# Scale vector first, and the latents' bias added late, three blocks at a time, in an eight-core decoder layer

## The chip, the cores and the metric

The kernel runs on all eight cores of one Trainium2 chip. No core talks to another: each computes the output of two of the sixteen blocks of 128 tokens. The metric is the device time of the slowest core in microseconds. Engines are named as in the profile: PE is TensorE (PEld its weight loads), DVE VectorE, ACT ScalarE, POOL GpSimd, SP the engine that issues most transfers.

## The reference, cut to what matters

One layer: a modulated norm, then attention on low-rank latents beside a convolution module, then a gated feed-forward part. What the change touches is the beginning:

```python
mod = (c_act @ w_ada + b_ada)[:, None, :]
sh1, sc1, gt1, sh2, sc2, gt2 = jnp.split(mod, N_MOD, axis=-1)
h = rms_norm(x, g_mix) * (1 + sc1) + sh1
proj = h @ w_in                       # latents: the first 384 + 256 + 32 columns
q = (rms_norm(q_lat, g_q) @ w_uq)
k_rope = apply_rope(k_rope, cos, sin)
kv = (rms_norm(kv_lat, g_kv) @ w_ukv)
```

With a1 = (1 + sc1) * g_mix, the latents of a token are rstd * (x @ (a1 * w)) + sh1 @ w. The second term is the same row of 672 numbers for all tokens: the bias. The scale a1 is needed before any weight can be used, the bias only before the latents' own norm. All is float32; a product on PE is made of three passes of split operands (high and low parts), which ACT (high) and DVE or POOL (low) prepare.

## The kernel before, in words

The program is three stages, each a block of five hand-ordered engine programs with a barrier after it: `latents` (L105), `attend` (L638) and `mix`. The change is in `latents`. The engines there meet by semaphores alone; each engine's order is the order of the code.

**Modulation.** SP loads sixteen slices of `w_ada` of 512 KB into a ring of four (`load_ada`, L202); slice n + 4 waits for product n. DVE multiplies and accumulates eight slices for the shift (`products(0)`, L536), then eight for the scale (`products(1)`). PE sums over partitions (`mod_sums`, L410), DVE adds `b_ada` (`added`, L549). From the shift ACT forms `bprod` (L312) and PE the bias row (`bias_sums`, L481) in two banks of PSUM, which ACT later copies to SBUF. From the scale DVE forms a1 (L608); then ACT and DVE split the scaled latent weights into high and low parts, eight slices (L383, L614). The sine and cosine tables (`rotation`, L517) are DVE work between these.

**The loop.** Sixteen blocks of x are loaded in three buffers (`load_x`, L211). In its iteration b each engine does:
- ACT: the root for rstd of block b (L391), the high part and the squares of x for block b + 2 (L324, L329), the statistics of the latents of block b - 1 (`lat_stats`), the high part of the transposed latents of block b - 3 (`turn_high`), from iteration 9 on one of seven up-projection weights (`up_high`).
- POOL: the low part of x of block b + 2 (L254), the rotation of the key part of block b - 1 (`rope`).
- PE: 24 matmuls of block b (L438; blocks 0 and 8, the core's own, have 24 more for the queries, L442), the sum of squares of block b + 1 (L425), the transposes of block b - 2 (`turn`, L446) through two PSUM banks in turn: the transposes of unit u wait until DVE has taken unit u - 2 (L451). A unit is a block's key-value latents or an own block's query latents.
- DVE: block b - 1 out of PSUM, times rstd plus bias (`rest_of`, L563), rstd of block b (L622), the reduction of the squares of block b + 1 (L597), the normalisation of block b - 1 (L575), the low part of the transposes of block b - 3 (`turn_low`, L583, L586), from iteration 9 on an up weight's low part (L634).

After block 15 PE projects the own queries (`own_queries`, L464) and does the last transposes. SP issues the two up weights' transfers (1152 and 1024 KB) right behind the load of x for block 5 (L229 to L236), once the bias and the split weights are done, since they lie where `w_ada` and `w_lat` lay. x of block 6 is issued behind them. The stage after starts with PE's L924.

Of the kernel before, what the change touches and what calls it, by code (L numbers as in the profile page):

```python
# [56 lines left out]
LATW = KVL + ROPE  # L57
WLAT = QL + LATW
# [46 lines left out]
def latents(nc, w, k, places):  # L105
# [4 lines left out]
    wlat_at = sb.at  # L110
# [4 lines left out]
    rows = Places(nc, "latents_rows", wlat_at, sb.at)  # L115
    mask_rows = [(rows(f"{n}_raw", [SLOTS, 2 * SEQ]), rows(f"{n}_hi", [SLOTS, 2 * SEQ], F32R)) for n in ("key", "qry")]
# [31 lines left out]
    early = Places(nc, "latents_early", k.uk_at, k.prob_at)  # L148
    ang, turns = early("ang", [P, BLOCKS * ROPE]), early("turns", [P, BLOCKS * ROPE])
    bprod = early("bprod", [P, 2, WLAT])  # L150
# [4 lines left out]
    B_SS = (3, B_BIAS)  # L155
    PARTS = (SH1, SC1)
# [4 lines left out]
    UP_BLOCK = 9  # L161
# [11 lines left out]

    with ExitStack() as ctx:
        def sem(name):
# [7 lines left out]
        (cleared, consts_set, eye_set, c_ready, mod_step, mod_summed, mod_added, a1_done, bias_prod, bias_done,  # L183
         bias_moved) = (
            sem(n) for n in "cleared consts_set eye_set c_ready mod_step mod_summed mod_added a1_done bias_prod "
            "bias_done bias_moved".split())
        (wl_hi, wl_lo, x_hi, x_sq, x_red, x_lo, ss_done, std_done, rstd_done, kv_done, lat_done) = (
            sem(n) for n in
            "wl_hi wl_lo x_hi x_sq x_red x_lo ss_done std_done rstd_done kv_done lat_done".split())
# [4 lines left out]
        rows_loaded, rows_set, rows_stored = (sem(n) for n in "rows_loaded rows_set rows_stored".split())  # L194

        with nc.Block() as block:

            @block.sync
            def _(sp):
# [39 lines left out]
            def _(pool):  # L239
# [18 lines left out]
                def rope(b):  # L258

                    t = lat[:, b % 3, KVL:LATW]  # L260
                    half = ROPE // 2
                    pool.wait_ge(lat_done, squared[b])
# [17 lines left out]
                for b in range(BLOCKS + 1):  # L280
                    if b + 2 < BLOCKS:
                        x_low(b + 2)
                    if b:
                        rope(b - 1)

            @block.scalar
            def _(act):
# [15 lines left out]
                act.dma_start(k.kr_dram[ROPE:].rearrange("p a t -> p (a t)"), mask_rows[0][1][:, :].bitcast(F32))\  # L303
                    .then_inc(rows_stored, 16)
                act.dma_start(k.qrows_dram, mask_rows[1][1][:, :].bitcast(F32)).then_inc(rows_stored, 16)

                act.wait_ge(mod_added, 1)
                for f in range(DT):
                    act.wait_ge(wlat_loaded[f // 2], 16)
                    if f >= 2:  # L310
                        act.wait_ge(bias_done, f - 1)
                    act.activation(bprod[:, f % 2], wraw[:, f], ACT.Identity,  # L312
                                   scale=k.mod[:, SH1 * DT + f:SH1 * DT + f + 1]).then_inc(bias_prod, 1)
# [17 lines left out]
                def lat_stats(unit):  # L331

                    kind, i = UNITS[unit]
                    src, width = (lat[:, i % 3, 0:KVL], KVL) if kind == "kv" else (qlat[:, i, :], QL)
                    act.wait_ge(lat_done, unit + 1)
# [32 lines left out]
                def up_high(n):  # L368

                    raw_, split, gain = ups[n]  # L370
                    if n == 0:
                        act.wait_ge(up_loaded, 32)
                        act.wait_ge(trig_done, 2)
                    act.activation(split[0], raw_, ACT.Identity, scale=gain).then_inc(up_hi, 1)

                act.wait_ge(rows_stored, 32)
                for b in range(2):
                    x_high(b)
                    x_square(b)
# [5 lines left out]
                act.wait_ge(bias_done, DT)  # L385
                act.activation(bias[:, 0:QL], ps[:, B_BIAS, 0:QL], ACT.Copy).then_inc(bias_moved, 1)
                act.activation(bias[:, QL:], ps[:, B_BIAS + 1, 0:LATW], ACT.Copy).then_inc(bias_moved, 1)
                for b in range(BLOCKS + 3):
                    if b < BLOCKS:
                        act.wait_ge(ss_done, b + 1)  # L390
                        act.activation(std[:, b:b + 1], ps[:, B_SS[b % 2], b:b + 1], ACT.Sqrt, bias=k.eps[:, :],  # L391
                                       scale=1.0 / D).then_inc(std_done, 1)
                    if b + 2 < BLOCKS:
                        x_high(b + 2)
                        x_square(b + 2)
                    if 1 <= b <= BLOCKS:
                        for unit in units_of[b - 1]:
                            lat_stats(unit)
                    if b >= 3:
                        for unit in units_of[b - 3]:  # L400
                            turn_high(unit)
                        if (b - 3) % 4 == 3:
                            store_kr(b - 3)
# [5 lines left out]
            def _(pe):  # L409
# [8 lines left out]
                def sum_squares(b):  # L418
                    pe.wait_ge(x_red, b + 1)
                    if b == 1:  # L420

                        pe.wait_ge(bias_moved, 2)
                    if b >= 2:
# [1374 lines left out]
```

## Time and profile before

| | us |
|---|---|
| median of 3 runs | 682.57 |
| lowest and highest run | 677.17, 684.12 |
| the profiled execution | 675.8 |
| its span on core 0, the slowest | 674.0 |
| PE busy | 585.8 (87%) |
| DVE busy | 370.7 (55%) |
| ACT busy | 358.8 (53%) |
| POOL busy | 404.3 (60%) |

The profiled execution is 6.8 us below the median of the runs. The page's line of PE in 40 slices of 16.9 us shows where PE is least busy:

```profile
PE   0348989989888899887899999986999999999993
PEclk9986989989998999997699999987999999999998
DMA  7982843001233332300466752398376756565611
```

Each digit is a tenth. PE does nothing in the first slice, little in the second and third, and the granted clock is below full in the third and fourth. `latents` is the first nine slices.

### The profile page before, as it was taken

Reading aid. Unit: us, or ns where it says so; the run is one execution under the profiler, and the core shown is the slowest. Engines: PE = TensorE matmul, PEld = TensorE weight load, DVE = VectorE, ACT = ScalarE, POOL = GpSimd, SP = SyncE. Lnnn points to the kernel's source line nnn. Section 1 sums busy time; section 2 is a strip of 40 time slices with the busy share of each in tenths; the row PEclk is TensorE's granted clock in tenths of the full one; section 3 lists DMA queues with packets and bytes.
Section 4 is the critical chain, followed back from the end, with each engine's and each line's share of the span. In section 5 each row is a group of like instructions: output and inputs, shape, how many; then the busy total and the mean of one; then the engine's idle time right before and its main releaser. Section 6 shows DMA issues by size and latency. Waiting matters only on the chain.

```text
span 674.0 us, 10830 instructions; the slowest of 8 cores (663.0 to 674.0 us)
## 1 busy us (share of the span) xinstructions
PE 585.8 (87%) x4074; PEld 546.1 (81%) x4074; DVE 370.7 (55%) x680; ACT 358.8 (53%) x630; POOL 404.3 (60%) x282
## 2 busy tenths in 40 slices
PE   0348989989888899887899999986999999999993
PEld 0338988878677677776799999975999999999993
DVE  2658896955778878865299984836122222110003
ACT  3348776744665656778444436536444444434431
POOL 0004784510078778225497885857689999877871
PEclk9986989989998999997699999987999999999998
DMA  7982843001233332300466752398376756565611
GB/s 206 276 281 72 257 134 101 2 20 53 76 89 100 96 108 81 139 1 1 160 214 212 261 186 94 100 292 295 104 244 216 252 186 192 177 179 165 175 53 62
DMA packets 34404, 99.67 MB, mean 148 GB/s; under 512 B 3904, under 2 KB 4928, under 8 KB 33856
## 3 DMA queue, kind: packets, MB, share of 16 engines
q1 hardware_dynamic: 32432, 95.22, 45.6%
q10 hardware_dynamic: 1920, 3.76, 1.7%
q8 instruction: 32, 0.52, 0.3%
q14 instruction: 20, 0.16, 0.1%
HBM read 97.33 MB, written 1.64 MB: 147 GB/s over the span
## 4 chain that ended last, share of the span: by engine, by line
PE 35%; DVE 11%; DMA 2%; ACT 1%; issue 1%; DVEq 0%; SPq 0%; ACTq 0%
PE ps L1389 34%; DVE ps L1520 7%; PE ps L1375 1%; DMA kept_rest_raw<-in_w_out 1%; DMA kept_rest_raw<-in_w_glu 1%; DVE kept_attn_attn L1525 1%; DVE mix_final_final L1640 0%; DVE mix_macc_macc L1480 0%; DVE kept_a L1527 0%; DVE mix_gate L1603 0%; ACT kept_rest_wt L1283 0%; DVE ps L1516 0%; DVE mix_nrm L1635 0%; DVE mix_nrm L1592 0%; DVE mix_h_h L1598 0%
## 5 line engine op out<-in xcount | busy, mean ns | idle before, releaser
L1267 POOL TENSOR_TENSOR kept_ring_wt<-kept_rest_raw,kept_ring_wt 128x1024 fp32r<-128x1024 f32 (+1 forms) x47 | 111.3, 2369 | 37.1 <-ACT kept_ring_wt L1283 37.1
L1389 PE MATMUL ps<-mix_h_h,kept_ring_wt 128*128 128x256 f32 x792 | 97.6, 283 | 6.5 <-DVE mix_h_h L1598 6.5
L1389 PEld LDWEIGHTS ps<-mix_h_h,kept_ring_wt 128*128 128x128 f32 x792 | 96.2, 191 | 7.1 <-issue 6.2
L1283 ACT ACTIVATE kept_ring_wt<-kept_rest_raw 128x1024 fp32r<-128x1024 f32 (+1 forms) x47 | 49.0, 1042 | 78.0 <-PE ps L1389 64.3
L1267 POOL TENSOR_TENSOR kept_ring_wt<-kept_ring_raw,kept_ring_wt 128x1024 fp32r<-128x1024 f32 (+1 forms) x32 | 77.3, 2418 | 17.3 <-ACT kept_ring_wt L1283 17.2
L254 POOL TENSOR_TENSOR latents_xs<-latents_xraw,latents_xs 128x1024 fp32r<-128x1024 f32 x16 | 38.5, 2407 | 76.6 <-ACT latents_xs L324 76.5
L1620 DVE TENSOR_TENSOR ps<-ps,mix_over_act_out 128x256 f32<-128x256 f32 x22 | 9.5, 432 | 98.9 <-PE ps L1389 94.1
L438 PE MATMUL ps<-latents_wlat,latents_xs 128*128 128x288 f32 x384 | 61.1, 312 | 1.8 <-DVE latents_wlat L614 1.8
L1389 PE MATMUL ps<-kept_own_h,kept_ring_wt 128*128 128x256 f32 (+1 forms) x432 | 58.6, 297 | 1.8 <-PEq L735 1.8
L1389 PEld LDWEIGHTS ps<-kept_own_h,kept_ring_wt 128*128 128x128 f32 x432 | 57.9, 193 | 2.2 <-issue 2.2
L438 PEld LDWEIGHTS ps<-latents_wlat,latents_xs 128*128 128x128 f32 x384 | 57.0, 201 | 2.0 <-issue 1.8
L1283 ACT ACTIVATE kept_ring_wt<-kept_ring_raw 128x1024 fp32r<-128x1024 f32 (+1 forms) x32 | 33.4, 1047 | 44.0 <-PE ps L1389 39.8
L1267 POOL TENSOR_TENSOR kept_rest_wt<-kept_rest_raw,kept_rest_wt 128x1024 fp32r<-128x1024 f32 (+1 forms) x17 | 43.2, 2540 | 11.0 <-ACT kept_rest_wt L1283 11.0
L1389 PE MATMUL ps<-mix_hid_hid,kept_ring_wt 128*128 128x256 f32 x396 | 49.3, 282 | 0.0
L1389 PEld LDWEIGHTS ps<-mix_hid_hid,kept_ring_wt 128*128 128x128 f32 x396 | 47.7, 188 | 0.3
L1520 DVE SCALAR_TENSOR_TENSOR ps<-mix_u,kept_wdw,ps 128x256 f32<-128x256 f32 x116 | 45.8, 475 | 0.0
L951 PE MATMUL ps<-attend_key_key,kept_qry 98*128 98x512 f32 x144 | 41.9, 421 | 2.5 <-ACT attend_prob_prob L820 2.5
L820 ACT ACTIVATE attend_prob_prob<-ps,attend_small_ntop 128x1024 f32<-128x1024 f32 x24 | 26.8, 1116 | 23.8 <-DVE attend_small_ntop L1049 23.8
L975 PEld LDWEIGHTS ps<-attend_pt_pt,kept_val_val 128*128 128x128 f32 x192 | 28.2, 206 | 13.0 <-DVE attend_pt_pt L1016 11.2
L975 PE MATMUL ps<-attend_pt_pt,kept_val_val 128*128 128x256 f32 x192 | 30.9, 307 | 8.0 <-DVE attend_pt_pt L1016 8.0
L769 POOL TENSOR_TENSOR attend_ada_wada<-attend_ada_wada,kept_c_act 128x512 f32<-128x512 f32 x28 | 29.3, 1047 | 13.5 <-DMA attend_ada_wada<-in_w_ada 13.5
L771 POOL TENSOR_TENSOR attend_ada_macc<-attend_ada_macc,attend_ada_wada 128x512 f32<-128x512 f32 x28 | 35.9, 1281 | 2.2
(223 smaller groups left out, 1245.8 us busy)
## 6 DMA issues: line engine op xcount, KB each, us to landing
kept_rest_raw<-in_w_gu SPq DMA_DIRECT2D x26, 512.0 KB, 4.7
kept_ring_raw<-in_w_gu SPq DMA_DIRECT2D x18, 512.0 KB, 4.8
latents_keys_wada<-in_w_ada SPq DMA_DIRECT2D x16, 512.0 KB, 8.0
latents_xraw<-in_x SPq DMA_DIRECT2D x16, 512.0 KB, 4.1
attend_ada_wada<-in_w_ada SPq DMA_DIRECT2D x32, 256.0 KB, 2.8
mix_wada_wada<-in_w_ada SPq DMA_DIRECT2D x16, 512.0 KB, 7.1
kept_rest_raw<-in_w_gate SPq DMA_DIRECT2D x10, 512.0 KB, 4.6
kept_rest_raw<-in_w_down SPq DMA_DIRECT2D x9, 512.0 KB, 4.6
```

The costliest lines, as they stand in the source:

```text
L254: pool.tensor_tensor(xs[:, b % XBUFS, 1], xraw[:, b % XBUFS], xs[:, b % XBUFS, 0].bitcast(F32), ALU.subtract)\
L438: ins = pe.matmul(ps[:, B_KV + b % 2, 0:LATW], xs[:, b % XBUFS, m, f, :], wlat[:, s, f, QL:], start=(f == 0 and s == m == 0), stop=(f == D ...
L769: pool.tensor_tensor(src, src, scale, ALU.mult).then_inc(ada_step, 1)
L771: pool.tensor_tensor(macc[:, q % 2, :], macc[:, q % 2, :], src, ALU.add).then_inc(ada_step, 1)
L820: act.activation(prob[:, g % 3, :], ps[:, b:b + 2, :].rearrange("p a t -> p (a t)"), ACT.Exp, bias=ntop[:, n:n + 1], scale=SCALE, accum_ou ...
L951: ins = pe.matmul(out, k.qry[0:KROWS, h, m, s, :], key[0:KROWS, h % KBUFS, n, c * BANK:(c + 1) * BANK], start=(m == n == 0), stop=(m == 1 ...
L975: ins = pe.matmul(ps[:, B_OUT, 0:2 * P], val[:, h // 2, place + 4 * c + j, h % 2, :], pt[:, c, j].rearrange("p a t -> p (a t)"), start=(be ...
L1267: pool.tensor_tensor(wt[j % WT][:, 1, 0:tiles], raw[j % RAW][:, 0:tiles], wt[j % WT][:, 0, 0:tiles].bitcast(F32), ALU.subtract).then_inc(w ...
L1283: act.activation(wt[j % WT][:, 0, 0:tiles], raw[j % RAW][:, 0:tiles], ACT.Copy).then_inc(w_hi, 1)
L1389: ins = pe.matmul(out_, wt[j % WT][:, s, f], moving(n, m), start=(first and n == 0 and s == m == 0), stop=(last and n == len(tiles) - 1 an ...
L1520: ins = dve.scalar_tensor_tensor(dst, src, scale, acc, ALU.mult, ALU.add)
L1620: dve.tensor_tensor(staged(t), ps[:, bank_of("up", 2 * t + 1), 0:TOK], act_out[:, t % 2, 0:TOK], ALU.mult).then_inc(dve_taken, 1)
```

## The change

- The scale is computed first (`PARTS = (SC1, SH1)`), the shift second. DVE does both parts of `rotation` before the first product. The shift's products are spread over loop iterations 0 to 6 (one each, two in iteration 6), accumulated in PSUM.
- SP loads x of block 0 ahead of the latent weights, and interleaves x of blocks 3 to 7 with the slices 9 to 13 of `w_ada`.
- Blocks 0 to 7 leave PSUM without bias. Blocks 0 to 10 each have a row of SBUF of their own (`early`), the later ones share three as before. PE's `mod_sums(1)` comes after block 7. In iteration 8 ACT spreads the shift over 128 columns (`sh1b`) and PE forms the bias from it and the raw weights after block 8 and the sum of squares of block 9. ACT copies it in iteration 9.
- What follows the rows out of PSUM (`shift`, statistics, rotation, normalisation, and later transposes) is done three blocks per iteration: blocks 0 to 2 in iteration 9, 3 to 5 in 10, 6 to 8 in 11, 9 to 11 in 12, then one. PE transposes them one iteration later, ACT and DVE take the transposes two iterations later.
- The up weights' transfers stand behind x of block 10, still waiting for the bias; their splitting starts in iteration 12.
- The sum of squares has one bank; it waits for the root before. The mask rows are moved as 128 partitions of 64 elements. In iteration 0 PE's sum of squares of block 0 comes after block 0.

```diff
-    PARTS = (SH1, SC1)
+    PARTS = (SC1, SH1)
...
-    UP_BLOCK = 9
+    UP_BLOCK = 12
+
+    POST = (9, 9, 9, 10, 10, 10, 11, 11, 11, 12, 12, 12, 13, 14, 15, 16)
+    posts = [[b for b in range(BLOCKS) if POST[b] == i] for i in range(BLOCKS + 3)]
+    MODS = (1, 1, 1, 1, 1, 1, 2)
...
                 for n in range(DT):
                     load_ada(n)
+                load_x(0)
                 for i in range(DT // 2):
                     two = slice(2 * i, 2 * i + 2)
                     sp.dma_start(wraw[:, two], w["w_lat"][:, two]).then_inc(wlat_loaded[i], 16)
-                for n in range(DT, 2 * DT):
-                    load_ada(n)
-
-                sp.wait_ge(rows_stored, 32)
-                for b in range(BLOCKS):
+                load_x(1)
+                load_x(2)
+                load_ada(DT)
+                for i in range(1, 6):
+                    load_x(i + 2)
+                    load_ada(DT + i)
+                load_ada(DT + 6)
+                load_ada(DT + 7)
+                for b in range(8, BLOCKS):
                     load_x(b)
-                    if b == 5:
+                    if b == 10:
 
                         sp.wait_ge(mod_step, 2 * DT)
                         sp.wait_ge(bias_done, DT)
...
+                if b == EARLY:        # ScalarE, EARLY = 8
+                    act.wait_ge(mod_added, 2)
+                    for f in range(DT):
+                        act.activation(sh1b[:, f], k.ones[:, :], ACT.Identity, scale=...)
+                if b == EARLY + 1:
+                    act.wait_ge(bias_done, DT)
...
                     if b + 2 < BLOCKS:
                         x_high(b + 2)
                         x_square(b + 2)
-                    if 1 <= b <= BLOCKS:
-                        for unit in units_of[b - 1]:
+                    for i in posts[b]:
+                        for unit in units_of[i]:
                             lat_stats(unit)
-                    if b >= 3:
-                        for unit in units_of[b - 3]:
+                    for i in posts[b - 2] if b >= 2 else ():
+                        for unit in units_of[i]:
                             turn_high(unit)
...
                 for b in range(BLOCKS + 2):          # TensorE
                     if b < BLOCKS:
                         block_latents(b)
+                    if b == 0:
+                        sum_squares(0)
+                    if b == EARLY - 1:
+                        mod_sums(1)
                     if b + 1 < BLOCKS:
                         sum_squares(b + 1)
+                    if b == EARLY:
+                        bias_sums()
                     if b == BLOCKS:
                         own_queries()
-                    if b >= 2:
-                        for unit in units_of[b - 2]:
+                    for i in posts[b - 1] if b else ():
+                        for unit in units_of[i]:
                             turn(unit)
...
+                def shift(unit):                      # VectorE
+                    kind, i = UNITS[unit]
+                    at, bank, width = (row(i), B_BIAS + 1, LATW) if kind == "kv" else (qlat[:, i, :], B_BIAS, QL)
+                    dve.wait_ge(taken, unit + 1)
+                    dve.tensor_tensor(at, ps[:, bank, 0:width], at, ALU.add).then_inc(biased, 1)
...
                 for b in range(BLOCKS + 3):
+                    if b == EARLY:
+                        added(1)
                     if 1 <= b <= BLOCKS:
                         rest_of(b - 1)
...
+                    for _ in range(MODS[b] if b < len(MODS) else 0):
+                        product(mods)
+                        mods += 1
+                    for i in posts[b]:
+                        for unit in units_of[i]:
+                            if i < EARLY:
+                                shift(unit)
+                    for i in posts[b]:
+                        for unit in units_of[i]:
                             normalize(unit)
-                    if b >= 3:
-                        for unit in units_of[b - 3]:
+                    for i in posts[b - 2] if b >= 2 else ():
+                        for unit in units_of[i]:
                             turn_low(unit)
```

## Rows read from the trace of the kernel before

**Rows 1.** The cores view: span and mean granted clock of the profiled core.

```profile
core 0: 674.0 us, clock 0.945
```

**Rows 2.** The waits, 0 to 180 us: total, times, longest.

```profile
PE ps L414 <- DVE latents_macc_macc L546: 34.4, 2, 25.8
```

**Rows 3.** The windows view: span, busy per engine, clock, DMA share, GB/s.

```profile
66.40:105.20 38.80, 36.08 (x260) 35.42 (x258) 30.56 (x57) 26.47 (x65) 26.79 (x41) 0.96 0.62 184
...
105.20:133.30 28.10, 25.43 (x181) 24.12 (x178) 26.14 (x50) 22.36 (x55) 17.51 (x29) 0.94 0.14 43
```

**Rows 4.** The timeline, 0 to 110 us: start, us, engine, line, operation, count.

```profile
24.42 1.28 DVE L546 SCALAR_TENSOR_TENSOR latents_macc_macc<-latents_keys_wada,kept_c_act,latents_macc_macc 128x1024 f32<-128x1024 f32 x1 [3.80 <-DMA latents_keys_wada<-in_w_ada]
...
25.85 3.54 PE L414 MATMUL ps<-kept_ones,latents_macc_macc 128*128 128x1 f32 x16 [25.85 <-DVE latents_macc_macc L546]
...
29.70 2.14 DVE L531 SCALAR_TENSOR_TENSOR latents_early_ang<-latents_early_turns,latents_early_ang 128x512 f32<-128x512 f32 x3
...
30.61 9.97 PE L484 MATMUL ps<-latents_early_bprod,kept_ones 128*128 128x384 f32 x28 [1.22 <-ACT latents_early_bprod L312]
...
50.36 4.67 POOL L254 TENSOR_TENSOR latents_xs<-latents_xraw,latents_xs 128x1024 fp32r<-128x1024 f32 x2 [48.50 <-ACT latents_xs L324]
...
53.34 1.72 DVE L608 SCALAR_TENSOR_TENSOR kept_a<-kept_mod,kept_vec 128x8 f32<-128x8 f32 x1
...
56.05 6.72 DVE L614 SCALAR_TENSOR_TENSOR latents_wlat<-latents_keys_wraw,kept_a,latents_wlat 128x672 fp32r<-128x672 f32 x8 [0.99 <-ACT latents_wlat L383]
...
57.12 1.06 PE L438 MATMUL ps<-latents_wlat,latents_xs 128*128 128x288 f32 x3 [1.77 <-DVE latents_wlat L614]
```

**Rows 5.** VectorE's groups by form, 0 to 200 us: busy us, mean ns.

```profile
L597 DVE TENSOR_REDUCE latents_xsq<-latents_sq 128x128 f32<-128x1024 f32 x16 | 32.1, 2009 | 2.2 <-ACT latents_sq L329 2.2
...
L546 DVE SCALAR_TENSOR_TENSOR latents_macc_macc<-latents_keys_wada,kept_c_act,latents_macc_macc 128x1024 f32<-128x1024 f32 x14 | 18.0, 1284 | 12.3 <-DMA latents_keys_wada<-in_w_ada 11.6
...
L563 DVE SCALAR_TENSOR_TENSOR latents_lat<-ps,latents_rstd,latents_free_bias 128x288 f32<-128x288 f32 x16 | 8.1, 506 | 4.6 <-PE ps L442 3.8 <-PE ps L438 0.8
...
L583 DVE TENSOR_TENSOR kept_latn<-ps,kept_latn 128x256 fp32r<-128x256 f32 x16 | 6.6, 413 | 2.9 <-ACT latents_free_krs L354 2.9
...
L586 DVE TENSOR_TENSOR latents_free_krs<-ps,latents_free_krs 32x128 fp32r<-32x128 f32 x16 | 4.3, 269 | 0.0
...
L575 DVE TENSOR_SCALAR latents_lat<-latents_lat,latents_lrstd 128x256 f32<-128x256 f32 x16 | 8.5, 533 | 0.6
...
L634 DVE SCALAR_TENSOR_TENSOR kept_uk<-latents_later_ukv_raw,kept_vec,kept_uk 128x512 fp32r<-128x512 f32 x2 | 1.5, 742 | 1.4 <-ACT kept_uk L374 1.4
```

**Rows 6.** The timeline of TensorE, 95 to 155 us.

```profile
97.31 0.64 PE L438 MATMUL ps<-latents_wlat,latents_xs 128*128 128x288 f32 x3
...
104.77 0.28 PE L425 MATMUL ps<-kept_ones,latents_xsq 128*128 128x1 f32 x2
...
120.90 3.44 PE L438 MATMUL ps<-latents_wlat,latents_xs 128*128 128x288 f32 x24
...
133.26 3.44 PE L438 MATMUL ps<-latents_wlat,latents_xs 128*128 128x288 f32 x24
...
146.66 8.51 PE L924 MATMUL ps<-kept_uv,kept_latn 128*128 128x512 f32 x30 [2.71 <-PEq L196]
```

**Rows 7.** The timeline again, one block's statistics on ScalarE.

```profile
68.69 0.41 ACT L338 ACTIVATE latents_free_junk<-latents_lat 128x256 f32<-128x256 f32 x1
...
69.22 0.29 ACT L341 ACTIVATE latents_lstd<-latents_lss,kept_eps 128x1 f32<-128x1 f32 x1
```

**Rows 8.** The timeline of TensorE, 84 to 95 us, a block at the low clock.

```profile
87.86 0.38 PE L425 MATMUL ps<-kept_ones,latents_xsq 128*128 128x1 f32 x2 [2.02 <-DVE latents_xsq L597]
...
88.47 4.88 PE L438 MATMUL ps<-latents_wlat,latents_xs 128*128 128x288 f32 x24
```

**Rows 9.** The timeline, the up weights' load and ScalarE's wait on x.

```profile
67.43 0.33 SPq L235 DMA_DIRECT2D latents_later_uq_raw<-in_w_uq  x1
...
81.25 1.06 ACT L324 ACTIVATE latents_xs<-latents_xraw 128x1024 fp32r<-128x1024 f32 x1 [3.01 <-DMA latents_xraw<-in_x]
```

More of the change, by code:

```diff
@@ L113, in latents @@
     xs = sb("xs", [P, XBUFS, 2, DT, P], F32R)
[L115 to L116 removed]
+    late = [Places(nc, f"latents_late{i}", k.h_at + (2 * i + 1) * SEQ * 2, k.h_at + (2 * i + 2) * SEQ * 2) for i in range(3)]
+    ang, turns = late[0]("ang", [P, BLOCKS * ROPE]), late[0]("turns", [P, BLOCKS * ROPE])
+    sh1b = late[1]("sh1b", [P, DT, P])
+    mask_rows = [(late[2](f"{n}_raw", [P, ROWW]), late[2](f"{n}_hi", [P, ROWW], F32R)) for n in ("key", "qry")]
     sq = sb("sq", [P, 2, DT, P])
@@ L172, in latents, with row @@
     squared = [units_of[b][-1] + 1 for b in range(BLOCKS)]
+    def row(b):
+        return early[:, b] if b < SLOTTED else lat[:, b % 3]
     with ExitStack() as ctx:
@@ L194, in latents, with full, i_of @@
         rows_loaded, rows_set, rows_stored = (sem(n) for n in "rows_loaded rows_set rows_stored".split())
+        def full(engine, unit):
+            engine.wait_ge(biased if i_of(unit) < EARLY else taken, unit + 1)
+        def i_of(unit):
+            kind, i = UNITS[unit]
+            return i if kind == "kv" else OWN[i]
         with nc.Block() as block:
@@ L258, in rope @@
                 def rope(b):
-                    t = lat[:, b % 3, KVL:LATW]
+                    t = row(b)[:, KVL:LATW]
                     half = ROPE // 2
-                    pool.wait_ge(lat_done, squared[b])
+                    full(pool, units_of[b][0])
                     if b:
@@ L279, in _ @@
                 x_low(1)
[L280 to L284, printed above, removed]
+                for i in range(BLOCKS + 1):
+                    if i + 2 < BLOCKS:
+                        x_low(i + 2)
+                    for b in posts[i]:
+                        rope(b)
             @block.scalar
@@ L302, in _ @@
                 act.wait_ge(rows_set, 2)
[L303 to L313, printed above, removed]
+                act.dma_start(k.kr_dram[ROPE:].rearrange("p a t -> (p a t)").rearrange("(q c) -> q c", c=ROWW),
+                              mask_rows[0][1][:, :].bitcast(F32)).then_inc(rows_stored, 16)
+                act.dma_start(k.qrows_dram.rearrange("p t -> (p t)").rearrange("(q c) -> q c", c=ROWW),
+                              mask_rows[1][1][:, :].bitcast(F32)).then_inc(rows_stored, 16)
                 act.wait_ge(trig_step, 10)
@@ L333, in lat_stats @@
                     kind, i = UNITS[unit]
-                    src, width = (lat[:, i % 3, 0:KVL], KVL) if kind == "kv" else (qlat[:, i, :], QL)
-                    act.wait_ge(lat_done, unit + 1)
+                    src, width = (row(i)[:, 0:KVL], KVL) if kind == "kv" else (qlat[:, i, :], QL)
+                    full(act, unit)
                     if unit:
@@ L534, in rotation, with product @@
                     trig(dve.tensor_tensor(a3, a3, rope_c[:, 1, :].unsqueeze(1).broadcast_to(wide), ALU.mult))
[L536 to L547 removed]
+                def product(n):
+                    part, f = divmod(n, DT)
+                    scale, src = c_act[:, f:f + 1], wada[:, n % MOD_RING, :]
+                    acc = acc2 if part else macc[:, 0, :]
+                    dve.wait_ge(wada_loaded[n % MOD_RING], 16 * (n // MOD_RING + 1))
+                    if f == 0:
+                        if part:
+                            dve.wait_ge(mod_added, 1)
+                        ins = dve.tensor_scalar(acc, src, scale, None, ALU.mult)
+                    else:
+                        dve.wait_ge(mod_step, n)
+                        dst = macc[:, 1, :] if n == 2 * DT - 1 else acc
+                        ins = dve.scalar_tensor_tensor(dst, src, scale, acc, ALU.mult, ALU.add)
+                    ins.then_inc(mod_step, 1)
                 def added(part):
@@ L597, in reduce_squares @@
                     dve.reduce_sum(xsq[:, b % 2, :], sq[:, b % 2].rearrange("p f t -> p t f"), AX_X).then_inc(x_red, 1)
+                rotation(0)
+                rotation(1)
                 dve.wait_ge(vec_loaded, 16)
                 dve.wait_ge(c_ready, 1)
-                products(0)
-                rotation(0)
+                for f in range(DT):
+                    product(f)
                 added(0)
-                rotation(1)
-                products(1)
-                reduce_squares(0)
-                added(1)
                 dve.scalar_tensor_tensor(k.a1[:, :], k.mod[:, SC1 * DT:(SC1 + 1) * DT], 1.0, vec(k, "g_mix", 0, DT),
```

120 lines of the change are left out of this document (58 added, 62 removed).

## The prediction

> **What bounds the kernel now.** I read the cores view first [rows 1]: the sum below is for core 0, 674.0 us of span in an execution of 675.8, which is 6.8 below the median of the three runs. Then the waits up to 180 us [rows 2]: PE waits 34.4 us in two pieces for the two modulation sums. The timeline [rows 4] shows why: the last shift product ends at 25.70, the bias matmuls run from 30.61, beside the second eight slices, a1 is done at 55.06 and block 0 starts only at 57.12. The windows [rows 3] show the loop: in both stretches PE and DVE are busy nearly throughout (25.4 and 26.1 of 28.1 us in the second). So an earlier start is worth what it brings, but whatever it pushes into the loop is paid on PE or DVE. Block 15 starts at 133.26 and the next stage at 146.66, behind a barrier [rows 6]; what moves these two moves the end one for one.
>
> **Step 1, the start.** The rotation (ten operations like the three of 2.14 us, at most 7 us [rows 4]) fits mostly into DVE's waits for slices; but product 0 is later and slices 4 to 7 wait for products 0 to 3. I take 1.0 us (0 to 3). Then 25.70 + 1.0 + 3.54 for the sum + 0.8 for handover, add and a1 = 31.0. That a1 took 1.72 us for 8 columns, and ended 0.03 after POOL's (50.36 + 4.67) [rows 4]; if x of block 0 lands so that POOL works on it just then, up to 2.4 more. Block 0 starts 2.06 after a1 as before, at 33.1: **24.0 earlier**.
>
> **Step 2, iteration 0.** Before, block 1's sum of squares was ready when block 0 ended. Now DVE must split the weights (to a1 + 7.8), reduce block 0 (2.0), get its root by way of PE and ACT (0.6, or 1.9 with a table load behind it; taken 1.2) and reduce block 1 (2.0) before PE may start block 1: with handovers a1 + 13.5 = 44.5, PE idle for some 3 us.
>
> **Step 3, iterations 1 to 6.** DVE per iteration: out of PSUM 0.5, root 0.1, reduction 2.0, one product 1.28 [rows 5], less 0.1 for overlapping ends: 3.8. PE needs 3.44 + 0.15. Six of them and 0.8 for block 0's query row and for a clock that may be low after the idle time: 23.6, block 7 at 68.1. The x and `w_ada` transfers, 1 MB per 3.8 us, have gone as fast at the start and I cost them at nothing; if that cover fails PE waits for x.
>
> **Step 4, what was hidden and now stands on PE.** Block 7 3.44, the shift's sum 3.54 and 0.2, block 8 with its queries 7.46 (104.77 - 97.31 [rows 6]), 0.15, and the bias: 28 of its 32 matmuls took 9.97 with some waits [rows 4], so 9.5 (9 to 11.4). From 68.1 this gives **B = 92.4** for the end of the bias. Block 9 started at 105.2 before, so 12.8 of the 24 are left. DVE and ACT have nothing to post meanwhile.
>
> **Step 5, x of block 11.** SP's queue holds the two up weights behind the bias, and x of block 11 behind them. ACT wants that x directly after copying the bias; before, there were two blocks of slack and ACT still stood 3.01 us, until 81.25, 13.8 after the first of the two was issued at 67.43 [rows 9]. Now x lands at about B + 12.5 (9 to 14; the lower end if all three share a full-speed queue, the upper as the row shows). Queued behind ACT's wait: squares of block 11, then the statistics of four units, 0.73 each [rows 7]. DVE's last normalisation of iteration 9 is at B + 12.5 + 2.0 + 3.1 + 0.6 = 18.2, its reduction for block 11 ends at 20.7, then three shifts, statistics and normalisations of iteration 10: 23.9.
>
> **Step 6, the batches and the two PSUM banks.** PE in iteration b transposes what iteration b - 1 posted. Its third unit needs the low part of its first, and DVE takes that only in its iteration b + 1, behind its reduction and the new batch's statistics. PE cannot start block b + 1 before; and DVE's iteration b + 2 begins with that block's rows out of PSUM. So batch and block stand in series:
> - Iteration 11: DVE 2.5 to the reduction's end, 0.4 first shift, 3.1 statistics of four units, 0.6, then low part 0.6 (L583, L586), third transposes and fourth: PE starts block 11 at B + 32.5.
> - Iteration 12: block 3.44; then ACT's root, high part and squares of x 2.4, three statistics 2.2, normalisation 0.6, low part 0.6, third transposes 0.6: block 12 at + 42.4.
> - Iteration 13, by the same sum with one statistic but two transposes behind the wait: block 13 at + 51.5. Iteration 14 (no x left for ACT): block 14 at + 59.3. Block 15, no wait: + 63.4.
> Before, block 9 to block 15 took 28.1 us. This is 35.3 more.
> - Clock: PE idles 13 us before, and 3 to 5 in each of these iterations. After 2.02 us of idle time the next block took 4.88 instead of 3.44 [rows 8, 6]. Four blocks at 1.44: 5.8, taken 5 (0 to 9).
>
> **Step 7, the tail.** The last two up weights are split in iterations 17 and 18, after the last transposes, where before they were long done: one high and one low part, 0.7 + 0.74 [rows 5], and the store ahead: 2.0 (1 to 2.5).
>
> **Sum.** Block 15 starts at 92.4 + 63.4 + 5 = 160.8 against 133.26: 27.5 later; with the tail **+29.5**. Later stages are unchanged, nothing else waits on what moved. The eight shifts (DVE, 0.4 each) are in step 6; the mask rows (two long ACT copies less) lie beside waits: nothing. 675.8 + 29.5 = 705.3; runs are above or near this profile's, up to 6.8 more, so I say 707.
>
> **The port.** The seven products of iterations 0 to 6 and the low parts of x on POOL now lie side by side, which no row of before shows. What the rows show is the a1 above: two SBUF operands on DVE, held to POOL's end. The sum takes no such hold for the products, whose accumulator is in PSUM; held, each would lose up to 1.5 us, +10, which is rival C.
> The Trainium skill ("SBUF — State Buffer", Who interferes with whom) says that a DVE instruction with two SBUF inputs and a GpSimd instruction that reads SBUF exclude each other, and that one with at most one SBUF input does not contend. By that rule rival C does not occur, and the trace agrees on a1.
>
> **Rivals.**
> - A, faster: the batches overlap, with x of block 11 early enough and PE's third transposes not held. Its place is the stretch from B to block 15; DVE's work there is 6.5 + 5.8 + 7.9 + 7.1 + 6.4 and 3.3, or 37 us; with a better B by 2 and a shorter tail this is 675.8 - 4 = 672, and if DVE also overlaps some of ACT's part (33 us for the stretch), - 8: 668. Break-even is 38.9 us for the stretch (133.26 - 92.4 - 2.0); it decides the sign. For: the start is really 24 us earlier, and early iterations lose 1.2 us of DVE work each. Against: the wait on `turn_lo` two units back is untouched by the diff. Chance 0.07; near zero change, with half the series hidden, 0.06.
> - B, only x of block 11 is no stall (it lands by B + 6): 6.5 less, 697 to 700. For: the queue was at full rate only part of the time. Chance 0.13.
> - C, products held by POOL, or PE at the low clock throughout the late iterations, transposes too: + 8 to + 12, 714 to 719. Chance 0.12.
> - D, the scale's first use isn't earlier than 40 us since `w_lat` lands late, behind x of block 0: + 8, 713. Against: before, bias products used it from 29.7 on without a wait for it. Chance 0.03.
> - The forecast, + 19 to + 36: 0.59.
>
> **Range.** Low end of the forecast: no clock loss (- 5), x at B + 9 (- 3.5), the start (- 1), tail (- 1): 695. High: clock + 4, bias + 1.9, a1 + 2.4, x + 1.5, on the median's level: 719. To hold 8 in 10 with B and part of A's side: 688 to 721. About 1% (6.8 us) is what a measurement can tell from no change. Faster by more 0.07, within 0.06, slower 0.87.
>
> **What would show it.** Start: block 0's first matmul at 33 (30 to 36). Step 2: PE idle before block 1. Step 4: bias matmuls directly after block 8, ending near 92. Step 5: ACT's longest wait for x of block 11, some 11 us. Step 6: PE waiting in its transposes for DVE's L583/L586 counterparts, in iterations 10 to 13, and blocks 11 to 14 started 8 to 10 us apart. Step 7: an up weight's low part as DVE's last operation of the stage. I am wrong if blocks 10 to 15 follow each other at 5 to 6 us.

## The result, and the profile after

The change made the kernel **slower**: median 707.4 us of four runs against 683.4 us for the kernel before, ratio 1.037 (95%: 1.021 to 1.053). The execution profiled took 699.58 us, its slowest core 697.8 us. All times below come from cores or runs without the disturbance that at times lengthens one die; where a run of an experiment had it, its undisturbed cores are compared.

The slowdown lies wholly ahead of the next stage. That stage's first matmul (L924 before, L976 after) starts, as a mean over the eight cores, at 145.9 us before and at 170.0 after: **24.0 us later**. From there to the end a core takes 520 to 527 us before and 518 to 528 after. This start is the measure of all experiments below, since it moves the end one for one.

First the timeline of the slowest core, core 2, up to block 2 (columns as in [rows 4]).

```profile
24.60 1.28 DVE L574 SCALAR_TENSOR_TENSOR latents_macc_macc<-latents_keys_wada,kept_c_act,latents_macc_macc 128x1024 f32<-128x1024 f32 x1 [0.58 <-DMA latents_keys_wada<-in_w_ada]
...
26.04 3.54 PE L440 MATMUL ps<-kept_ones,latents_macc_macc 128*128 128x1 f32 x16 [26.04 <-DVE latents_macc_macc L574]
...
29.82 0.17 DVE L650 SCALAR_TENSOR_TENSOR kept_a<-kept_mod,kept_vec 128x8 f32<-128x8 f32 x1
...
32.04 1.06 PE L461 MATMUL ps<-latents_wlat,latents_xs 128*128 128x288 f32 x3 [2.46 <-DVE latents_wlat L656]
...
44.67 0.59 PE L448 MATMUL ps<-kept_ones,latents_xsq 128*128 128x1 f32 x2 [2.38 <-DVE latents_xsq L641]
45.12 6.11 PE L461 MATMUL ps<-latents_wlat,latents_xs 128*128 128x288 f32 x24
```

Block 0 starts at 32.0 where it started at 57.1 [rows 4], 25.1 us earlier. The last line is one block at the low level of the clock after 2.4 us without work: 6.1 us for what takes 3.4.

Then the same timeline of TensorE from the end of the early blocks to the next stage (the line at 90.47 is block 9).

```profile
72.04 1.84 PE L440 MATMUL ps<-kept_ones,latents_macc_macc 128*128 128x1 f32 x16
...
81.56 9.29 PE L509 MATMUL ps<-latents_keys_wraw,latents_late_sh1b 128*128 128x384 f32 x32
90.47 3.57 PE L461 MATMUL ps<-latents_wlat,latents_xs 128*128 128x288 f32 x24
...
95.05 3.44 PE L461 MATMUL ps<-latents_wlat,latents_xs 128*128 128x288 f32 x24
111.83 0.59 PE L448 MATMUL ps<-kept_ones,latents_xsq 128*128 128x1 f32 x2 [13.33 <-DVE latents_xsq L641]
...
122.12 0.66 PE L478 MATMUL ps<-kept_ident,latents_early_lat 128*128 128x128 f32 x2 [8.33 <-DVE latents_free_qlat L619]
...
123.29 4.80 PE L461 MATMUL ps<-latents_wlat,latents_xs 128*128 128x288 f32 x24
...
133.77 0.66 PE L478 MATMUL ps<-kept_ident,latents_early_lat 128*128 128x128 f32 x2 [4.85 <-DVE latents_lat L619]
...
134.30 4.47 PE L461 MATMUL ps<-latents_wlat,latents_xs 128*128 128x288 f32 x24
...
143.00 0.41 PE L478 MATMUL ps<-kept_ident,latents_early_lat 128*128 128x128 f32 x2 [3.40 <-DVE latents_lat L619]
...
144.10 4.66 PE L461 MATMUL ps<-latents_wlat,latents_xs 128*128 128x288 f32 x24
...
152.26 0.41 PE L478 MATMUL ps<-kept_ident,latents_lat 128*128 128x128 f32 x2 [2.66 <-DVE latents_lat L619]
...
152.53 4.97 PE L461 MATMUL ps<-latents_wlat,latents_xs 128*128 128x288 f32 x24
...
157.76 3.44 PE L461 MATMUL ps<-latents_wlat,latents_xs 128*128 128x288 f32 x24
...
173.06 2.47 PE L976 MATMUL ps<-kept_uv,kept_latn 128*128 128x512 f32 x5 [4.63 <-PEq L214]
```

Lines with x24 are blocks 9 to 15. Block 10 starts at 95.1 and block 15 at 157.8; between them stand the first wait (13.3, for the reduction that hangs on x of block 11), the second (8.3, in the transposes) and three more in the transposes (4.9, 3.4, 2.7). The last four are each followed by a block of 4.5 to 5.0 us instead of 3.44. The profile puts the wait of 8.3 down to L619, a normalisation of the next batch that ends at 121.50. The third unit's own normalisation had ended at 108.7. What ends last before 122.12 is the low part of the first unit, at 122.02:

```profile
121.75 0.27 DVE L630 TENSOR_TENSOR latents_free_krs<-ps,latents_free_krs 32x128 fp32r<-32x128 f32 x1
```

This is the wait for the PSUM bank. The next reads the same way (L630 ends at 133.67, PE starts at 133.77).

Of the 25.1 us gained at the start 14.7 are left when block 9 starts (90.5 against 105.2 [rows 3]); the stretch from block 9 to block 15 grows from 28.1 to 67.3; the tail grows by 1.9. Together that is 26.4 us, against core 0 of before. As means over the eight cores: 15.1 left at block 9, the stretch 37.2 longer, the tail 2.0 longer, 24.0 in all.

The waits up to 185 us (total, times, longest) name the same ones.

```profile
ACT latents_xs L341 <- DMA latents_xraw<-in_x: 24.0, 4, 12.2
...
PE ps L448 <- DVE latents_xsq L641: 16.5, 3, 13.3
...
DVE latents_early_lat L600 <- ACT latents_free_bias L418: 15.2, 1, 15.2
...
PE ps L478 <- DVE latents_lat L619: 10.9, 3, 4.9
...
PE ps L478 <- DVE latents_free_qlat L619: 8.3, 1, 8.3
```

The wait of PE's that stood at the head before [rows 2], 34.4 us in two pieces, is 26.0 in one here. In its place are the late ones, and DVE's 15.2 us while PE works on the bias.

Windows of the start and of the late stretch (stretch, its length, busy PE, PEld, DVE, ACT, POOL, then clock, DMA share, GB/s):

```profile
24.00:42.00 18.00, 13.50 (x64) 13.48 (x65) 10.31 (x13) 11.39 (x13) 4.88 (x2) 1.00 0.97 320
...
92.00:158.00 66.00, 32.59 (x195) 30.41 (x194) 38.83 (x91) 31.53 (x93) 25.38 (x61) 0.74 0.26 80
```

In the late stretch PE is busy 49% and DVE 59%, where both were busy over 90% before [rows 3]: no engine bounds it, the chain between them does.

### The profile page after: what moved, and what is told of

It reads as the page before. It is cut to its first block and busy times, and to the rows that moved or that the text cites. A ratio compares the mean times of both kernels' runs of the same rounds, so it can differ in the third digit from the quotient of the medians.

```text
span 697.8 us, 10819 instructions; the slowest of 8 cores (685.3 to 697.8 us)
## 1 busy us (share of the span) xinstructions
PE 587.2 (84%) x4074; PEld 549.5 (79%) x4074; DVE 374.5 (54%) x689; ACT 349.5 (50%) x630; POOL 404.7 (58%) x282
## 5 line engine op out<-in xcount | busy, mean ns | idle before, releaser
L277 POOL TENSOR_TENSOR latents_xs<-latents_xraw,latents_xs 128x1024 fp32r<-128x1024 f32 x16 | 38.3, 2396 | 76.7 <-ACT latents_xs L341 76.5
L461 PE MATMUL ps<-latents_wlat,latents_xs 128*128 128x288 f32 x384 | 66.4, 330 | 2.5 <-DVE latents_wlat L656 2.5
L461 PEld LDWEIGHTS ps<-latents_wlat,latents_xs 128*128 128x128 f32 x384 | 62.4, 219 | 2.8 <-issue 2.5
L1089 DVE TENSOR_REDUCE attend_small_top<-ps 128x1 f32<-128x1024 f32 x24 | 29.2, 1216 | 12.3 <-PE ps L1003 12.2
```

What stands on the lines that cost most here:

```text
L277: pool.tensor_tensor(xs[:, b % XBUFS, 1], xraw[:, b % XBUFS], xs[:, b % XBUFS, 0].bitcast(F32), ALU.subtract)\
L461: ins = pe.matmul(ps[:, B_KV + b % 2, 0:LATW], xs[:, b % XBUFS, m, f, :], wlat[:, s, f, QL:], start=(f == 0 and s == m == 0), stop=(f == D ...
L1089: dve.reduce_max(top[:, g:g + 1], ps[:, b:b + 2, :].rearrange("p a t -> p (a t)"), AX_X)\
```

## Experiments

All edits are to the changed kernel unless said otherwise. The first four ran on one chip, the other four on a second one. The changed kernel itself was not run on the first, so experiments 1 to 4 are compared with the trace of the result above: 170.0 as the mean of the cores, 169.7 on cores 0 to 3. Its second trace, experiment 8, is at 170.6, so a difference under 1 us says nothing.

**1. x of blocks 11 to 13 ahead of the up weights.** Step 5 alone.

```diff
-                    if b == 10:      # SP: the up weights' transfers behind x of this block
+                    if b == 13:
```

> The changed kernel with one edit: the two up weights' transfers stand behind x of block 13 instead of block 10, so x of blocks 11 to 13 is loaded before the bias is done. Theory (x of block 11 lands 13.0 us after the bias ends and everything of iteration 9 queues behind ScalarE's wait): the 12.2 us wait goes, the first normalisation starts some 10 us earlier, block 11 starts near B + 22 instead of B + 32.6 (B is the end of the bias, 90.7), the next stage some 10 us earlier; 9 to 11 us less than the changed kernel, about 697. Rival (the series of batches takes the time back, or the up weights now arrive late for iteration 12): less than 4 us.

On cores 0 to 3 the next stage starts at 161.0 on average, against 169.7 on the same cores of the changed kernel: **8.7 earlier**, where 10 were expected. ScalarE's first work after copying the bias, on core 1:

```profile
89.15 0.49 ACT L417 ACTIVATE latents_free_bias<-ps 128x384 f32<-128x384 f32 x1 [8.88 <-PE ps L509]
...
89.82 1.06 ACT L341 ACTIVATE latents_xs<-latents_xraw 128x1024 fp32r<-128x1024 f32 x1
```

x is there, and no wait stands on the line. TensorE on the same core:

```profile
99.58 0.38 PE L448 MATMUL ps<-kept_ones,latents_xsq 128*128 128x1 f32 x2 [2.77 <-DVE latents_xsq L641]
...
109.87 0.66 PE L478 MATMUL ps<-kept_ident,latents_early_lat 128*128 128x128 f32 x2 [9.20 <-DVE latents_free_qlat L619]
...
111.04 5.25 PE L461 MATMUL ps<-latents_wlat,latents_xs 128*128 128x288 f32 x24
...
122.50 4.70 PE L461 MATMUL ps<-latents_wlat,latents_xs 128*128 128x288 f32 x24
...
132.40 4.86 PE L461 MATMUL ps<-latents_wlat,latents_xs 128*128 128x288 f32 x24
```

The 13.3 us wait is 2.8, but the 9.2 in the transposes and the spacing of 11.5 and 9.9 us stay. Two separate stalls.

**2. Four PSUM banks for the transposes.** Step 6 alone: the third unit of a batch no longer needs the low part of its first. (Banks 2 and 6 are free by then. `own_queries` writes bank 2, so it now waits for the low part of block 12, the last unit in that bank.)

```diff
+    TURNS = (4, 5, 2, 6)
...
-                    bank = B_TURN + unit % 2
+                    bank = TURNS[unit % 4]
...
-                    if unit >= 2:
-                        pe.wait_ge(turn_lo, 2 * (unit - 1))
+                    if unit >= 4:
+                        pe.wait_ge(turn_lo, 2 * (unit - 3))
```

> The changed kernel with one edit: the transposes go through four PSUM banks (4, 5, 2, 6) instead of two, so a unit's transposes wait for the low part of the unit four back, not two back; the own queries wait for block 12's low part, since they use bank 2. Theory (the third and fourth transposes of a batch wait for VectorE's next iteration, so batch and block stand in series): TensorE's waits of 8.3, 4.9, 3.4 and 2.7 us in its transposes go, block 11 starts near B + 24 instead of B + 32.6, blocks 11 to 15 follow at 6 to 8 us instead of 8 to 11, the low clock is less common: 10 to 15 us less than the changed kernel, about 695. Rival (ScalarE's and VectorE's own chain through statistics and normalisation sets the pace of a batch, not the banks): 3 us less or nothing.

The next stage starts at 160.6 on average, **9.4 earlier**, a little less than the range expected. TensorE on core 1:

```profile
110.51 0.59 PE L449 MATMUL ps<-kept_ones,latents_xsq 128*128 128x1 f32 x2 [13.05 <-DVE latents_xsq L643]
...
113.41 4.19 PE L462 MATMUL ps<-latents_wlat,latents_xs 128*128 128x288 f32 x24
...
120.92 0.41 PE L479 MATMUL ps<-kept_ident,latents_early_lat 128*128 128x128 f32 x2 [3.21 <-DVE latents_free_qlat L621]
...
122.42 4.75 PE L462 MATMUL ps<-latents_wlat,latents_xs 128*128 128x288 f32 x24
...
130.81 3.44 PE L462 MATMUL ps<-latents_wlat,latents_xs 128*128 128x288 f32 x24
...
137.65 3.44 PE L462 MATMUL ps<-latents_wlat,latents_xs 128*128 128x288 f32 x24
...
141.86 3.44 PE L462 MATMUL ps<-latents_wlat,latents_xs 128*128 128x288 f32 x24
```

The mirror image of experiment 1: x's 13 us stay, of the 8.3 there are 3.2 left, blocks 11 to 15 follow at 9.0, 8.4, 6.8 and 4.2 us. The 3.2 are still a wait for a bank: the fifth unit needs the low part of the first, which DVE takes behind its reduction and the next batch's normalisations; it ends at 120.82.

As means over the cores, block 15 starts at 141.2, which is 13.4 earlier than in the changed kernel (154.7) and inside the range expected. Behind block 15 some 4 us of this are lost again, by the wait that the edit adds to `own_queries`; experiment 3 shows it.

**3. Both.** The edits of 1 and 2 together.

> Both edits together: x of blocks 11 to 13 ahead of the up weights, and four PSUM banks for the transposes. Theory (two separate costs): the gains add up, 20 to 25 us less than the changed kernel, 682 to 687, next to the kernel before. Rival (both remove the same idle time): no more than the larger of the two alone, 692 or above.

On cores 0 to 3 the next stage starts at 151.2 on average: **18.5 earlier** than on the same cores of the changed kernel, where experiments 1 and 2 bring 8.7 and 8.4 on them. That is under the 20 to 25 expected, and 5.5 us over the kernel before (145.7 on these cores).

Block 15 tells more. It starts at 132.0 on these cores: 22.3 earlier than in the changed kernel (154.4), where 1 and 2 alone bring 8.7 and 12.7, and 0.3 earlier than in the kernel before (132.4). So the two costs add up, and up to block 15 the loss is gone. All that is left lies behind it: from block 15 to the next stage it takes 19.2 us, where the changed kernel takes 15.3 and the kernel before 13.3. The start of the own queries, on core 1 here and on core 0 before:

```profile
139.41 6.51 PE L499 MATMUL ps<-latents_later_uq,latents_keys_qlt 128*128 128x384 f32 x36 [2.88 <-DVE latents_free_krs L632]
...
136.79 6.51 PE L474 MATMUL ps<-latents_later_uq,latents_keys_qlt 128*128 128x384 f32 x36
```

The 2.9 us are the wait for block 12's low part, which the edit of experiment 2 brought in; on cores 0 and 2 the same 36 matmuls then take 8.1 us. The rest is the tail of step 7. As a whole, the comparable cores of this experiment's runs span 673.1 us on average, those of the kernel before on this chip 665.6.

**4. A short bias.** Bias sums over two of the eight slices, 8 matmuls for 32; the bias leaves out the other six. It asks whether the bias lies on the path.

```diff
+                        if f not in (0, DT - 1):
+                            continue
...
-                        ins.then_inc(bias_done, 1)
+                        ins.then_inc(bias_done, DT // 2)
```

> The changed kernel with six of the eight slices of the bias sum left out (the bias row is then a sum over two slices only): 8 instead of 32 matmuls. Theory (step 4: the bias stands alone on TensorE and all other engines wait for its end): 6/8 of 9.3 us, 7 us less than the changed kernel in the start of the next stage and in the time, about 700. Rival (the matmuls hide something else that ends as late, so that their end decides nothing): less than 2 us.

The eight matmuls take 2.51 us (L511 on core 1) where 32 took 9.29, so 6.8 less, and the next stage starts at 163.1, **6.9 earlier**. The bias is paid in full on the path.

Of whole kernels on this chip few runs can be compared: 702.6 us for experiment 1 (one run), 700.3 and 701.7 for 2, 691.3 for 3 (one run), 693.5 and 695.3 for 4, and 685.9 for the kernel before (one run). Expected were 697, 695, 682 to 687 and 700. They are too few for a verdict; the starts of the next stage carry the argument.

**5. Statistics of iteration 9 ahead of x of block 11 on ScalarE.** Is it only ACT's order that passes the late x on to DVE?

```diff
+                    if b == EARLY + 1:
+                        for i in posts[b]:
+                            for unit in units_of[i]:
+                                lat_stats(unit)
                     if b + 2 < BLOCKS:
                         x_high(b + 2)
...
-                    for i in posts[b]:
+                    for i in posts[b] if b != EARLY + 1 else ():
```

> The changed kernel with one edit on ScalarE: in iteration 9 alone the statistics of blocks 0 to 2 stand ahead of its wait for x of block 11, not behind it. The transfer is as late as before. Theory (the late x costs in two ways: what is queued behind the wait, 3.1 us of statistics and a normalisation, and the reduction of block 11's own squares): only the first part is won, the next stage starts 3 to 4 us earlier than in the changed kernel, near 166 (mean of the cores 170.0), against 9 when x itself is early. Rival (the statistics were the whole cost): 9 us earlier, near 161.

Next stage at 169.1 on average; the unedited changed kernel of this job (experiment 8) is at 170.6: 1.4 earlier, little more than the 0.6 between two traces of the changed kernel, where 3 to 4 were expected and the rival had 9. The rival is out; my own size was also too large. On core 2, VectorE after its batch (columns as above):

```profile
104.40 0.16 DVE L671 RECIPROCAL latents_rstd<-latents_std 128x1 f32<-128x1 f32 x1 [5.99 <-ACT latents_std L407]
...
109.35 2.00 DVE L623 TENSOR_SCALAR latents_early_lat<-latents_early_lat,latents_lrstd 128x256 f32<-128x256 f32 x1
```

The normalisations now run during the transfer, but the next thing DVE wants is block 10's root, and that too is behind x of block 11 in ACT's order. The reduction for block 11 itself cannot be earlier than x. The second line is a normalisation of 0.35 us elsewhere that took 2.00 here, beside POOL's low part of x.

**6. The kernel before, with half of the up weights' transfer moved** from behind x of block 5 to behind x of block 8. Does the same queue cost anything before?

```diff
                         sp.dma_start(uq_raw[:, :, :], w["w_uq"]).then_inc(up_loaded, 16)
+                    if b == 8:
                         sp.dma_start(ukv_raw[:, :, :, :].rearrange("p f i m -> p f (i m)"), w["w_ukv"]).then_inc(up_loaded, 16)
```

> The kernel before with one edit: the second of the two up weights' transfers (1024 KB) stands behind x of block 8 instead of block 5. Theory (ScalarE's 3.0 us wait for x of block 6, and the low clock after it, come from 2.2 MB ahead of that x): the wait goes or falls under 1 us, the next stage starts 2 to 4 us earlier than 145.9. Rival (VectorE's work per iteration takes the time back, or the wait only moves to x of block 9): 0 to 1 us.

681.6 us, ratio 1.002 (0.996 to 1.009): no change in the time. The next stage starts at 144.6 on average for 145.9, or 144.3 for 145.8 on cores 2 to 7, under the expected 2 to 4. But the wait was no slack. ScalarE's wait for x is gone on all eight cores; before it was 2.2 to 3.8 us on five of them (3.0 on core 0 [rows 9]) and 0.0 to 0.8 on the other three. The time from block 0 to block 9 falls by 1.5 to 4.7 us on the five and by 0.0 to 0.3 on the three, from 47.1 to 45.4 as the mean. So the same queue did cost something before, on some cores, and my expectation was too large since it took core 0 for all.

**7. Bias ahead of block 8.** Experiment 3, and the bias before block 8 instead of after it, so that block 8 and the statistics can overlap; batches start in iteration 8, the last two up weights are split in iteration 16, no longer in 17 and 18. ACT's copy of the bias moves to iteration 8 with it.

```diff
-    UP_BLOCK = 12
+    UP_AT = (11, 12, 13, 14, 15, 16, 16)
-    POST = (9, 9, 9, 10, 10, 10, 11, 11, 11, 12, 12, 12, 13, 14, 15, 16)
+    POST = (8, 8, 8, 9, 9, 9, 10, 10, 10, 11, 11, 12, 13, 14, 15, 16)
...
+                    if b == EARLY:
+                        bias_sums()
```

> A version for the better: the changed kernel with x of blocks 11 to 13 ahead of the up weights, four PSUM banks for the transposes, the bias matmuls ahead of block 8 instead of behind it, every batch one iteration earlier (0 to 2 in 8, 3 to 5 in 9, 6 to 8 in 10, 9 and 10 in 11, then one), and the last two up weights split in iteration 16 under the own queries. Theory (VectorE's 15 us wait for the bias is idle time into which a batch fits, beside block 8 on TensorE): next stage 6 to 9 us earlier than with both edits alone (151.2), at 142 to 145, 1 to 4 us before the kernel before (145.9); the time the same as before's within 1%. Rival (the end is set by TensorE's own 95 us of work from block 0 on and by the batches' chain): 148 or later, slower than before by 2 us or more.

682.4 us, ratio 1.001 (0.995 to 1.007) **to the kernel before**: all of the loss is gone and none of the gain came. The next stage starts at 145.6 on average, just above the expected 142 to 145. Windows on core 6 (columns as above):

```profile
92.00:132.00 40.00, 30.71 (x209) 28.93 (x207) 33.49 (x73) 27.73 (x81) 21.49 (x49) 0.91 0.19 63
```

Over the eight cores block 9 starts at 91.6, 12.8 earlier than before (104.4), and block 15 at 130.8, 1.8 earlier (132.6): the stretch takes 39.2 us instead of 28.2. Behind block 15 it takes 14.9 us for 13.3, and 1.3 us of it is again the own queries' wait for a low part, so that only 0.3 us are left at the next stage. DVE is busy for 84% of the window. The shifts, statistics, normalisations and transposes of eight blocks that did not happen early have to happen here. The bias also took 11.0 us at this place on six of the cores (9.3 on two), while DVE waited 10.1 for it.

**8. The changed kernel again**, beside 5 to 7.

> The changed kernel again, on the chip of these runs, so that the edits are compared on one chip. Expected: next stage at 170 (mean of the cores), 24 us after the kernel before; time 3.5% above it.

700.2 us, ratio 1.033 (1.026 to 1.041), next stage at 170.6.

## Why the prediction was right, and where its steps missed

Direction, mechanism and time (707, measured 707.4) were right, but the time is closer than its sum deserved. The sum said +29.5 us and the next stage moved by 24.0 (26.4 between the two profiled cores). These 5.5 us are B, 2.8 too late (92.4 for 89.6), and the stretch from there to block 15, 3.4 too long (68.4 for 65.0), less 0.7 for the core that the sum starts from. They were made up by the level: I took the median 1.7 above the sum, while the profiled executions stand about 8 below the medians of this comparison, before and after. That the time came out within 0.4 us is luck. The upper bound of 719 is also not the sum of its terms: 705.3 and 9.8 make 715.1, or 716.8 with the 1.7.

- **Step 1** said 24.0 earlier, block 0 at 33.1; measured 25.1, at 32.0. The rotation hid better: the last product ended at 25.88, 0.2 later than before, not 1.0. a1 took 0.17 us, not 1.72, as POOL's low part ended 0.4 us before it this time.
- **Step 2** said block 1 at 44.5; 45.1, and 44.0 to 45.9 on the cores. PE's pause was 2.4 us. Its price in clock was not in step 2: the block took 3.4 us on three cores, 4.8 to 6.1 on five. Step 3 held 0.8 for this and the query row; it was nearly enough: after a slow block PE's next ones follow at 3.4 us until they meet DVE's pace of 3.65.
- **Step 3**, 3.8 an iteration and block 7 at 68.1: measured 3.4 to 3.65, at 68.8 on core 2 and 67.6 as the mean.
- **Step 4**, B = 92.4: 90.9 on core 2, 89.6 as the mean. The term that was mis-sized is the shift's sum, 3.54 priced and 1.84 measured. I took the duration of the same 16 instructions from [rows 4], where they were PE's first after 26 us without work (before's second sum, after 8.5 us without, took 3.57); behind a block they run in half the time. The bias took 9.29 for 9.5, block 8 the 7.46 of the working.
- **Step 5**, x of block 11 at B + 12.5: B + 13.0 on core 2 and between 9.3 and 13.2 on all, so that block 11 starts at B + 30.8 on average where core 2 has B + 32.4 and I said 32.5. This spread between the cores was not in the sum, 1.7 us of it. The transfers on core 2, 90 to 106 us (KB each, us from issue to landing):

```profile
latents_xraw<-in_x SPq DMA_DIRECT2D x3, 512.0 KB, 12.0
latents_later_uq_raw<-in_w_uq SPq DMA_DIRECT2D x1, 1152.0 KB, 7.6
latents_later_ukv_raw<-in_w_ukv SPq DMA_DIRECT2D x1, 1024.0 KB, 11.3
```

  x lands behind the two up weights, 2.2 MB, as the prediction had it. Experiment 1 shows that this costs 8.7 us at the next stage.
- **Step 6**, blocks 11 to 15 at B + 32.5, 42.4, 51.5, 59.3, 63.4 and 5 for the clock in all: measured 32.4, 43.5, 53.3, 61.7, 66.9. With the excess of the slow blocks (1.4, 1.0, 1.2, 1.5, which is 5.1 here and 3.9 to 5.7 on the cores) taken out, the last is 61.8 for 63.4. The mean over the cores is B + 65.0 for 68.4. The series through the two banks is shown by experiment 2 (13.4 us at block 15, 9.4 at the next stage), and is apart from the x stall by experiment 3.
- **Step 7**, 2.0: 1.9 on core 2, 2.0 as the mean. VectorE's last operation of the stage is an up weight's low part (L686, at 171.97).
- **The start of the sum**: core 0 of before is 0.7 later at the next stage than the mean of its cores; measuring against it makes the change look better by that.

**The port.** No product was held: all eight took 1.27 to 1.36 us on every core. On core 2, one beside POOL's low part of x:

```profile
52.75 2.40 POOL L277 TENSOR_TENSOR latents_xs<-latents_xraw,latents_xs 128x1024 fp32r<-128x1024 f32 x1 [3.79 <-ACT latents_xs L341]
...
53.82 1.28 DVE L574 SCALAR_TENSOR_TENSOR ps<-latents_keys_wada,kept_c_act,ps 128x1024 f32<-128x1024 f32 x1
```

1.28 us, as it takes alone. With two operands in SBUF it is otherwise, on the same core:

```profile
135.00 2.39 POOL L277 TENSOR_TENSOR latents_xs<-latents_xraw,latents_xs 128x1024 fp32r<-128x1024 f32 x1
136.23 1.99 DVE L686 SCALAR_TENSOR_TENSOR latents_later_uq<-latents_later_uq_raw,kept_vec,latents_later_uq 128x768 fp32r<-128x768 f32 x1
137.35 0.97 POOL L290 TENSOR_TENSOR latents_rtmp<-latents_early_lat,latents_keys_cos 128x32 f32<-128x32 f32 x1
```

1.99 for 1.02 elsewhere, past POOL's end at 137.39; and POOL's next, 0.25 elsewhere, takes 0.97 until DVE's end. So the half of rival C that rests on the products is out. The Trainium skill ("SBUF — State Buffer", Who interferes with whom) lets one SBUF input pass and makes two exclude GpSimd's reads; the traces agree on both. The same section counts `tensor_scalar` on one SBUF input among the operations that can, when their operands allow it, use both ports and then contend, an exception that the prediction left out; experiment 5's normalisation of 2.00 agrees with it.

**Rivals.** A needed the stretch from B to block 15 under 38.9 us; it took 65.0. Experiment 7 comes to the break-even only after removing both stalls. B (no stall on x) is experiment 1: its 8.7 us lies above my 6.5. C's other half, the low clock throughout the late iterations, came in part: the granted clock is 0.74 from 92 to 158 us, and the slow blocks cost the 5 us of step 6. D did not occur.

**What stays open.** Why x of block 11 lands up to 6 us apart on different cores (ScalarE's wait ends between 98.1 and 104.0) was not tried. Batches of one or two blocks instead of three, and DVE taking the low parts ahead of a batch's normalisations, were not run; either could shorten the series that four banks only loosen. Nor was experiment 3 run without the own queries' wait for block 12, which would leave about the 2.0 us of the tail (an estimate from its trace).

## What to carry to other kernels

Work put off from a loop's start is not gone: it comes back where the buffers, banks and queues were sized for one unit at a time, and there a wait that cost little (before, PE waited at most 0.6 us at a time in its transposes on core 0, and ScalarE up to 3.8 us for x behind two large transfers, on five cores) stands in series. Before moving an engine's start forward, add up what the bounding engine must do in the rest of the loop; here the 25 us of earlier start were down to 13 at block 9, after PE had done the bias alone, and met 11 us more between blocks 9 and 15 even with both stalls mended. After an edit that frees a buffer, look at who else waits for that buffer: experiment 2 moved some 4 us behind block 15. When costing a moved instruction, take its duration from a row in which its engine was as busy beforehand as it will be in the new place.

## What the runs showed of the hardware that was not expected

- After a long idle time TensorE's first matmuls run at half speed, and the windows view does not show it. The 16 sums with 1 column took 3.54 us at 26.0 and 1.84 at 72.0; block 0's groups of three matmuls of 288 columns take 1.06 at 32.0, 0.74 at 37.2 and 0.56 at 38.3. The window 24 to 42 gives a granted clock of 1.00, but core 2's first clock record begins only at 37.6 us, just where the groups get shorter, and the view counts the time without a record as full. So durations show the level there. The Trainium skill ("TensorE: Matmul & The Clock Gate", What's actually happening) calls the throttled level the default that activity releases; the durations agree with it.
- After a pause of 2.4 us, the same on all eight cores, block 1 took 3.4 us on three cores, 4.8 to 4.9 on three and 6.1 on two. The granted clock from 44.5 to 51.2 us is 0.50 on core 2 (6.1 us) and 1.00 on core 0 (3.4 us). So a cost of this kind can be given only as a range.
